# A branch on the core's number ahead of a whole eight-core program: core 7 runs one copy, cores 0 to 6 another

## The diff under test

The program is written twice, by two calls of `build` with the same tensors, semaphores and places in memory. Ahead of them each engine loads the number of its core; where it is 7 the engine runs the first copy, else the second. The two copies hold the same instructions.

```diff
 def build(nc, wts, wfa, xnat, xall, xown, pown, params, padm, clf, ck, cv, s0,
-          o_y, o_k, o_v, o_vs, o_f, o_st, o_ss, o_cv):
+          o_y, o_k, o_v, o_vs, o_f, o_st, o_ss, o_cv, tag, sb, ps, sems):
     ctx = ExitStack()
     with ctx:
         def sem(name):
-            return ctx.enter_context(nc.semaphore(name))
+            return sems(name)
 
 
         M_ALL = 53200
-        SB_BASE = (nc.sbuf_base + 31) // 32 * 32
-        sb = ctx.enter_context(nc.sbuf_tensor("sb", [P, M_ALL], F32))
-        ps = ctx.enter_context(nc.psum_tensor("ps", [P, 8, 512], F32))
+        SB_BASE = (nc.sbuf_base - 4 * M_ALL + 31) // 32 * 32
...
-    build(nc, *args)
+    with ExitStack() as ctx:
+        sb = ctx.enter_context(nc.sbuf_tensor("sb", [P, 53200], F32))
+        ps = ctx.enter_context(nc.psum_tensor("ps", [P, 8, 512], F32))
+        made = {}
+
+        def sems(name):
+            if name not in made:
+                made[name] = ctx.enter_context(nc.semaphore(name))
+            return made[name]
+        core = nc.partition_id()
+        with nc.If(core >= 7):
+            build(nc, *args, "a", sb, ps, sems)
+        with nc.Else():
+            build(nc, *args, "b", sb, ps, sems)
     r = run_bass_kernel_spmd(nc, maps, core_ids=list(range(CORES))).results
```

More of the change, by code:

```diff
@@ L185, in rounded @@
         def rounded(name, *dims):
-            t = nc.alloc_sbuf_tensor_at(name + "_r", [P, int(np.prod(dims))], F32R, offset=SB_BASE + 4 * off[name])
+            t = nc.alloc_sbuf_tensor_at(name + "_r" + tag, [P, int(np.prod(dims))], F32R, offset=SB_BASE + 4 * off[name])
             return shaped(t[:, :], dims)
         def raw(name, *dims):
-            t = nc.alloc_sbuf_tensor_at(name + "_raw", [P, int(np.prod(dims))], F32, offset=SB_BASE + 4 * off[name])
+            t = nc.alloc_sbuf_tensor_at(name + "_raw" + tag, [P, int(np.prod(dims))], F32, offset=SB_BASE + 4 * off[name])
             return shaped(t[:, :], dims)
```

## The computation

```python
def trunk_layer(x, p, fox_past, gla_S0, conv_prev, ...):
    proj = x @ w_in
    qa, ka, va, fa, qb, kb, vb, rb, a1, ga, gb = jnp.split(proj, _split_points(), axis=-1)
...
    oa = fox_mixer(qa, ka, va, logf, fox_past)
    ya = oa.reshape(B, T, FOX_W) @ w_a_out
...
    merged = jax.nn.sigmoid(ga) * ya + jax.nn.sigmoid(gb) * yb
    x1 = layer_norm(ALPHA * x + merged @ w_o, ln1_g, ln1_b)
    up = x1 @ w_up
...
    ffn = (val * jax.nn.gelu(gate)) @ w_down
    x2 = layer_norm(ALPHA * x1 + ffn, ln2_g, ln2_b)
    e = (p @ w_pl) * jax.nn.sigmoid(x2 @ w_plg)
    y = layer_norm(ALPHA * x2 + e, ln3_g, ln3_b)
    return y, ka, va, logf.astype(x.dtype), S_fin.astype(x.dtype), conv_new
```

## Baseline

| | before |
|---|---|
| device time, median of 3 runs | 544.63 us (544.49 to 544.84) |
| span of the profiled execution, slowest core | 542.0 us (541.0 to 542.0 over the cores) |
| TensorE busy | 531.0 us, 98% of the span |
| VectorE, ScalarE, GpSimd busy | 266.2, 202.9, 53.9 us |
| granted TensorE clock, mean of a core | 0.995 to 0.997 |
| HBM traffic | 91.53 MB read, 2.33 MB written |

### Its profile

How to read it: one execution, slowest core, us unless ns; L and a number is a source line. 1 busy time by engine, 2 the same in 40 slices (tenths; PEclk the granted TensorE clock), 3 DMA queues, 4 the chain that set the end, 5 groups by cost and what they waited for, 6 DMA issues and landing times.

```text
span 542.0 us, 10019 instructions; the slowest of 8 cores (541.0 to 542.0 us)
## 1 busy us (share of the span) xinstructions
PE 531.0 (98%) x4050; PEld 490.4 (90%) x4050; DVE 266.2 (49%) x659; ACT 202.9 (37%) x386; POOL 53.9 (10%) x148
## 2 busy tenths in 40 slices
PE   8999999999999999999999999999999999999994
PEld 4789999987889887889988999998999999999993
DVE  0632504553106677676854316224876666510366
ACT  1652667873137364456323534003300000000265
POOL 0000000000001020000001000011233433201111
PEclk9999999999999999999999999999999999999998
DMA  8961111122335431345755546886789999898841
GB/s 212 328 210 39 40 41 39 41 79 77 103 122 173 119 107 57 101 135 169 233 195 173 195 156 199 268 267 198 228 260 276 280 297 277 259 287 268 265 163 44
DMA packets 26766, 94.51 MB, mean 174 GB/s; under 512 B 3000, under 2 KB 3912, under 8 KB 26592
## 3 DMA queue, kind: packets, MB, share of 16 engines
q1 hardware_dynamic: 26720, 93.87, 55.4%
HBM read 91.53 MB, written 2.33 MB: 173 GB/s over the span
## 4 chain that ended last, share of the span: by engine, by line
PE 92%; DVE 3%; DMA 2%; ACT 2%; issue 0%; SPq 0%; POOL 0%; ACTq 0%; DVEq 0%; POOLq 0%
PE ps L577 37%; PE ps L564 8%; PE ps L1047 8%; PE ps L565 8%; PE ps L566 8%; PE ps L695 3%; PE ps L696 3%; PE ps L697 3%; DMA x_raw_raw<-xall 2%; PE ps L791 1%; PE ps L814 1%; PE ps L950 1%; PE ps L864 1%; PE ps L758 1%; PE ps L771 1%; DVE sb L1453 1%
## 5 line engine op out<-in xcount | busy, mean ns | idle before, releaser
L577 PE MATMUL ps<-sb 128*128 128x146 f32 (+3 forms) x1696 | 218.3, 288 | 0.0
L577 PEld LDWEIGHTS ps<-sb 128*128 128x128 f32 x1696 | 213.9, 189 | 1.8 <-issue 1.2
L1453 DVE SCALAR_TENSOR_TENSOR sb<-sb 128x146 f32<-128x146 f32 (+3 forms) x178 | 59.8, 390 | 42.3 <-ACT sb L1172 39.2
L1166 ACT ACTIVATE sb<-ps 128x146 f32<-128x146 f32 (+9 forms) x103 | 37.0, 377 | 89.5 <-PE ps L566 28.6
L564 PE MATMUL ps<-xp_hi_r,ring_hi_r 128*128 128x348 f32 x180 | 58.7, 326 | 1.1 <-DVE xp_lo_r L1456 1.1
L565 PE MATMUL ps<-xp_lo_r,ring_hi_r 128*128 128x348 f32 x180 | 58.0, 322 | 0.0
L566 PE MATMUL ps<-xp_hi_r,ring_lo_r 128*128 128x348 f32 x180 | 57.9, 322 | 0.0
L1456 DVE TENSOR_TENSOR ring_lo_r<-sb,ring_hi_r 128x1024 fp32r<-128x1024 f32 (+2 forms) x32 | 37.2, 1178 | 35.5 <-ACT ring_hi_r L1166 34.0
L1047 PE MATMUL ps<-sb 128*128 128x144 f32 x352 | 43.3, 286 | 0.0
L1047 PEld LDWEIGHTS ps<-sb 128*128 128x128 f32 x352 | 43.2, 190 | 0.0
L1166 ACT ACTIVATE ring_hi_r<-sb 128x1024 fp32r<-128x1024 f32 (+2 forms) x32 | 32.5, 1021 | 21.5 <-PE ps L697 10.4
(11 more groups left out here) (220 smaller groups left out, 691.9 us busy)
## 6 DMA issues: line engine op xcount, KB each, us to landing
sb<-wts SPq DMA_DIRECT2D x151, 512.0 KB, 5.0
x_raw_raw<-xall SPq DMA_DIRECT2D x8, 521.0 KB, 11.5
sb<-xnat SPq DMA_DIRECT2D x8, 448.0 KB, 3.4
sb<-params SPq DMA_DIRECT2D x1, 1382.5 KB, 18.6
sb<-xown SPq DMA_DIRECT2D x1, 584.0 KB, 19.8
o_y<-sb SPq DMA_DIRECT2D x4, 144.0 KB
sb<-wts SPq DMA_DIRECT2D x2, 256.0 KB, 7.2
sb<-ck SPq DMA_DIRECT2D x1, 512.0 KB, 5.5
```

What stands on the lines that cost most here:

```text
L577: ins = mm(out, w[:, k0 + k, :], x[:, k, :], start=(k == 0), stop=(k == nk - 1))
L1166: return act.activation(out, in_, ACT.Copy, scale=scale)
L1453: return dve.scalar_tensor_tensor(out=out, in0=in0, scalar=scalar, in1=in1, op0=op0, op1=op1)
```

## Expected

The start's chain of waits was taken to bound the change, with TensorE busy 98% afterwards: load 1.6, fetch 2.1, sharing 0.5, compare and block entry 0.2, together 4.4 us, making 549.0 us, between 547.0 and 552.2.

## On the chip

Change in run time: +1.8%.

| | before | after |
|---|---|---|
| device time, median of 4 runs | 544.64 us (544.49 to 544.84) | 555.01 us (553.12 to 555.82) |
| ratio to before, 95% interval | | 1.0183 (1.0165 to 1.0201) |
| span of the profiled execution, slowest core | 542.0 us (core 3) | 553.4 us (core 5) |
| spans of cores 0 to 6 | 541.0 to 542.0 us | 547.2 to 553.4 us |
| span of core 7 | 541.3 us | 546.1 us |

The change costs 10.4 us, where 4.4 us were forecast. In all executions the device time is 1.7 to 2.0 us more than the span of the slowest core; in the four executions of the change the slowest span was 551.3 to 554.0 us, on core 5, 6, 0 and 5. Core 7, which takes the first copy, was never the slowest.

The account below looks back on a forecast made before the run.

Parts of the forecast that it names:

- That the start moves whole and nothing later takes it up: Program start: delay of SyncE's first issue moves the whole chain one for one; TensorE, busy 98% in between, absorbs nothing.
- The number's load, an estimated 1.6 us: Ahead of both copies: each engine loads its core's number from device memory in one short round trip, 1.6 us.
- That a far target is a matter of fetching: At the start, cores 0 to 6 jump over a program copy to instructions not prefetched; a fetch costs 2.1 us.
- The way to 545 us named as a rival: At the start: load and fetch overlap existing waits, target fetched under the load; near 545.0 us; chance within 0.2% 0.05.
- The price of the fetch, 2.1 us and 0.5 us for sharing: At the jump: 1.1 us packet transfer plus 1.0 us until first bytes; 0.5 us more for engines sharing queues.
- That the warm-up moves along with the loads: At the start: not stated; the prediction only had SyncE's delay move the whole chain one for one, without a warm-up term.
- That one core's sum is the cost of the kernel: Whole kernel: not stated; one sum of 4.4 us was made into 549.0 us, without a term for differences among cores 0 to 6.
- That core 7 pays at its end: Program end: core 7 falls through at the start but must jump at the end, where nothing hides it; no separate size.
- The program's doubled length cost nothing on the way: Between start and end: the doubled program costs nothing further, as each core fetches only its own copy.

## Afterwards

### Why the prediction was wrong: the far jump costs two holds, not one fetch, and the late data costs the clock

The main cause of the measured 10.4 us is a branch to code that had not been fetched. With the number loaded and the same compare and branch, but a target a few instructions away, the kernel took 546.6 us; with the target behind a whole copy of the program 555.0 us. Each taken against the kernel before as timed beside it, they cost 2.2 and 10.4 us, so the distance alone is worth 8.2 us: some 6.4 us at full clock, and some 1.8 us for the clock that it makes the slowest core lose.

**That the start moves whole and nothing later takes it up: right.** The first split product, the first that needs a row of x which ScalarE and VectorE have worked on, starts at 26.36 us on the slowest core where it started at 15.41 us, 11.0 of the 11.4 us by which the span grew. From 30 to 530 us TensorE is busy 499.6 us, with 499.3 us before. All but 0.4 us of what the change costs the slowest core is paid in the first 27 us.

**The number's load, an estimated 1.6 us: about right.** With the near target, two register loads, one behind the other, take 0.84 and 0.47 us and the compare and branch 0.05 us (in the change the loads took 0.83 and 0.66 us on core 5); SyncE's first issue moved from 0.72 to 2.27 us, and the time by 2.2 us (1.4 to 2.8 by the interval). The Trainium skill, in "Runtime: NRT & Kernel Launch", The ~15µs preamble/postamble breakdown, gives about 1.3 us for register loads at a program's start and calls it one round trip to HBM for a few words; the trace has 1.31 us, but in two loads.

**That a far target is a matter of fetching: right in kind.** With a near target no instruction packet moves in the first 6 us; with the far one, five move, one for each engine, at 3.2 to 3.5 us on core 5, and when the sides of the branch were exchanged, core 7 alone started late and was the slowest in every run, at 550.9 to 551.9 us, while cores 0 to 6 had 545.1 to 548.3 us. The Trainium skill, in "Runtime: NRT & Kernel Launch", Instruction fetch mechanics, says that a taken branch out of the two fetched pages has to fetch the target's page before it can go on; the near branch here, without a packet, and the far one, with five, agree with that.

**The way to 545 us named as a rival, that the load and the fetch hide behind what the program waits for anyway: did not come about.** Before the change the first load went out 0.72 us into the span and nothing was waited for ahead of it, so there was nothing to hide behind; with a near target the number's load alone is seen in full.

**The price of the fetch, 2.1 us and 0.5 us for sharing: the step that failed.** It was built from one packet's transfer (1.1 us) and the time until first bytes (1.0 us). With the clock kept up by a longer warm-up (below) the kernel still took 552.9 us, so this term was too small by itself: number and branch apart, 6.4 us for the 2.6. What follows the branch is longer, and there are two parts:

- From the branch to SyncE's first instruction of the target 2.9 to 3.9 us pass on cores 0 to 6, the 3.9 us on core 5. There the packets are through by 3.43 us, and the first issue starts at 6.21 us: 2.8 us go by after the last byte has moved (on the other cores 0.9 to 2.4 us). The packets of a core move within 0.2 to 1.0 us, so the time of a packet on the queue is the smaller part of a fetch.
- The first transfer after the jump is then held: its issue lasts 2.3 to 3.8 us on cores 0 to 6 against 0.38 us. The prediction had no term for it. It is not a lack of instructions: 60 semaphore increments put ahead of that transfer ran without a pause, one every 0.06 us, and the transfer behind them was issued in 0.39 us, in about the same total of 554.9 us. Nor did it go away when the target was moved by 40 instructions: it lasted 2.4 to 3.5 us, in 554.4 us. What holds it is open. A second set of five instruction packets moves meanwhile, and the hold ends 0.5 to 2.2 us after the last of them.

Together, with the number's load, the second issue of SyncE starts at 9.35 us on core 5 where it started at 1.16 us, 8.2 us later; the weights land in 7.3 us, and the first product starts 9.7 us later than before, at 16.74 for 7.04 us.

**That the warm-up moves along with the loads: assumed without a word, and wrong.** The start was taken as one block, and the sum has no term for the clock. But TensorE, which runs eight warm-up matmuls first, only needs VectorE's tile of ones for the warm-up, and neither has a transfer to issue: it began 5.4 us later than before (6.84 for 1.44 us), the loads' second issue 8.2 us later. So a gap opened behind the warm-up that was not there. On core 5 TensorE waited 3.6 us for weights, its granted clock fell to 0.50 between 18 and 22 us, and the first 24 products took 10.05 us instead of 7.28 us. With sixteen warm-up matmuls in place of eight, which fill the gap, the kernel took 552.9 us (552.6 to 553.1) instead of 555.0 us (553.1 to 555.8), with the same late loads. In it a core at full clock whose first product came at 17.17 us ended at 550.8 us, while core 5 of the change, with its first product at 16.74 us, ended at 553.4 us. So it is not only the lateness of the data. Against the kernel before as timed beside each, the longer warm-up gives back 1.8 us; that is net, as it delays cores whose data came early, and its size is uncertain, as the ratios give 1.4 us and their intervals (1.0141 to 1.0175 and 1.0165 to 1.0201) just overlap.

**That one core's sum is the cost of the kernel: assumed without a word, and wrong.** The gap is a draw. Seven cores jump, and the waits behind the warm-up were 0 to 3.6 us in one execution, with spans of 547.2 to 553.4 us. The time is that of the worst of seven: in four executions the slowest span was 551.3 to 554.0 us. Core 3, late but at full clock, had 549.2 us.

**That core 7 pays at its end: right, and of no account.** From the last stores' issue to the end core 7 takes 7.7 us where it took 4.0 us, a far jump of 3.7 us more. But it had saved the one at the start, and at 546.1 us it ended first. The program's doubled length cost nothing on the way, as forecast.

The sum as measured, in rises over the kernel before as timed beside each: 2.2 us for number and branch, 6.4 us for the far target at full clock (8.6 less 2.2 us), 1.8 us for the clock (10.4 less 8.6 us); forecast were 1.8, 2.6 and nothing.

### What to carry to other kernels

Price a branch by where its target lies: over a few instructions it was nearly free beside the load of the number it tests, while to code that had not been fetched it cost each core 2.9 to 3.9 us of silence and held its first transfer for 1.9 to 3.4 us longer than without the jump. Where cores must differ at the start, let them differ by data or by a short skipped body, or put the loads ahead of the branch; the latter was not tried. When a start moves, ask for each engine by how much: one that moves less than its data opens a gap, and on TensorE the clock may then be lost, on some cores and executions and not on others.

### What the runs showed of the hardware that was not expected

- Between the last instruction packet's bytes (3.43 us) and SyncE's first instruction behind the far jump (6.21 us) lie 2.8 us on core 5, and 0.9 to 2.4 us on the six other cores that jump.
- After a far jump, semaphore increments run at once, one every 0.06 us, while a transfer's issue is held for 2.3 to 3.8 us in place of 0.38 us.
- Waits of TensorE of 3.3 and 3.6 us behind the warm-up were followed by a granted clock of 0.78 and 0.50 in the stretch from 18 to 22 us. With SyncE's target moved by 40 instructions a core that had waited 3.5 us kept 1.00 in every stretch. With increments ahead of the first transfer a core that had waited 2.5 us fell to 0.68 from 14 to 18 us, while one that had waited 3.1 us kept 1.00. So the length of the wait alone does not tell whether the clock falls.
